# The low halves of three projection slots a layer move from VectorE to ScalarE and an adding load

**Profile.** The page is one execution under the profiler, slowest core; times in us unless marked ns, Lnnn a source line. Parts: engine busy times, 40 slices in busy tenths (PEclk is TensorE's granted clock), DMA queues, the critical chain, the costliest instruction groups (busy, mean ns, idle before and its releaser), DMA issues.

```text
span 1038.2 us, 21525 instructions
## 1 busy us (share of the span) xinstructions
PE 1020.0 (98%) x8546; PEld 840.4 (81%) x8546; DVE 899.9 (87%) x1795; ACT 550.4 (53%) x984; POOL 68.6 (7%) x90
## 2 busy tenths in 40 slices
PE   7999999999999999999999999999999999999997
PEld 5888895598888888888588888846888888888873
DVE  6999988987789999887989888988968989998766
ACT  5635455545667666435554463456546667654241
POOL 1000000011111220000000000000012111100000
PEclk9999999999999999999999999999999999999999
DMA  9621403255587883534413231224367787734222
GB/s 337 194 79 65 140 23 101 76 133 140 135 219 173 220 199 112 166 100 165 160 62 124 80 97 67 82 92 92 82 154 200 188 219 170 193 119 144 74 70 82
DMA packets 73748, 138.28 MB, mean 133 GB/s; under 512 B 8752, under 2 KB 9008, under 8 KB 73520
## 3 DMA queue, kind: packets, MB, share of 16 engines
q1 hardware_dynamic: 63280, 118.02, 34.7%
q0 software_dynamic: 10368, 18.88, 11.6%
HBM read 134.77 MB, written 2.10 MB: 132 GB/s over the span
## 4 chain that ended last, share of the span: by engine, by line
PE 86%; DVE 8%; DMA 2%; ACT 2%; issue 1%; SPq 1%; ACTq 0%; DVEq 0%
PE ps L806 32%; PE ps L698 31%; PE ps L875 12%; PE ps L902 4%; PE ps L702 3%; DVE ring L1717 3%; PE ps L1033 1%; DMA raw<-weights_dram 1%; DVE E L1881 1%; PE ps L1017 1%; ACT ring L1103 1%; DVE E L1833 1%; DMA xs<-x_dram 1%; PE ps L952 1%; SPq L634 0%
## 5 line engine op out<-in xcount | busy, mean ns | idle before, releaser
L1717 DVE SCALAR_TENSOR_TENSOR ring<-raw,ring 128x512 f16<-128x512 f32 (+2 forms) x368 | 323.6, 910 | 48.4 <-ACT ring L1103 48.3
L1103 ACT ACTIVATE ring<-raw 128x512 f16<-128x512 f32 (+2 forms) x368 | 281.6, 803 | 111.1 <-DVE raw L1682 58.5
L698 PE MATMUL ps<-hT,ring 128*128 128x256 f16 x1536 | 174.6, 273 | 0.0
L698 PEld LDWEIGHTS ps<-hT,ring 128*128 128x128 f16 x1536 | 149.9, 98 | 18.0
L806 PE MATMUL ps<-hT,ring 128*128 128x256 f16 x1296 | 153.9, 273 | 0.0
L806 PE MATMUL ps<-E,ring 128*128 128x256 f16 x1296 | 153.2, 273 | 0.0
L806 PEld LDWEIGHTS ps<-E,ring 128*128 128x128 f16 x1296 | 126.8, 98 | 14.7
L806 PEld LDWEIGHTS ps<-hT,ring 128*128 128x128 f16 x1296 | 126.8, 98 | 14.7
L698 PE MATMUL ps<-ring,hT 128*128 128x256 f16 x1152 | 133.3, 273 | 1.3 <-DVE hT L1841 1.2
L698 PEld LDWEIGHTS ps<-ring,hT 128*128 128x128 f16 x1152 | 112.0, 98 | 16.3 <-issue 1.9
L1881 DVE SCALAR_TENSOR_TENSOR E<-E,par 128x256 f32<-128x256 f32 x240 | 102.0, 477 | 0.2
(11 more groups left out here) (175 smaller groups left out, 1160.3 us busy)
## 6 DMA issues: line engine op xcount, KB each, us to landing
raw<-weights_dram SPq DMA_DIRECT2D x404, 256.0 KB, 3.6
raw<-weights_dram POOLq DMA_DIRECT2D x72, 256.0 KB, 5.2
gbc<-gains_dram SPq DMA_DIRECT2D x8, 512.0 KB, 6.3
xs<-x_dram SPq DMA_DIRECT2D x4, 512.0 KB, 7.0
U<-weights_dram SPq DMA_DIRECT2D x8, 256.0 KB, 8.0
out_dram<-xs SPq DMA_DIRECT2D x8, 256.0 KB, 2.0
cst<-consts_dram SPq DMA_DIRECT2D x1, 1296.0 KB, 12.5
bd<-pool_w_dram SPq DMA_DIRECT2D x8, 16.0 KB, 9.9
```

The source lines that it names most:

```text
L698: ins = mm(dst, st, mv_, start=first and i == 0, stop=last and i == 2, **kw)
L1103: return A(dst, src, ACT.Copy, scale=scale)
L1717: V.scalar_tensor_tensor(out=at[1], in0=src, scalar=W_SCALE, in1=at[0], op0=ALU.mult, op1=ALU.subtract).then_inc(lo_split, 1)
```

**Starting point.**

| | before |
|---|---|
| median of 3 runs | 1040.7 us |
| profiled execution, its own time | 1039.99 us |
| its span | 1038.2 us |
| TensorE matmul busy | 1020.0 us (98%) |
| VectorE busy | 899.9 us (87%) |
| ScalarE busy | 550.4 us (53%) |
| GpSimd busy | 68.6 us (7%) |
| low halves, VectorE, 368 instructions | 323.6 us |
| granted TensorE clock, mean | 0.999 |

**Computes.**

```python
for l in range(DEPTH):
    h = rms_norm(x, attn_pre_g[l])
    u = jnp.einsum('bsd,de->bse', h, w_in[l])
    u_conv, rq, rk, rv, rg, mq, mk, mv, u_pool = jnp.split(...)
    y = jnp.concatenate([conv_mixer(u_conv, ...), retention(rq, rk, rv, rg, ...),
                         moba_attention(mq, mk, mv), pool_mixer(u_pool, ...)], axis=-1)
    y = jnp.einsum('bse,ed->bsd', y, w_out[l])
    x = x + rms_norm(y, attn_post_g[l])
    h = rms_norm(x, ffn_pre_g[l])
    f = silu(h @ w_gate[l]) * (h @ w_up[l])
    x = x + rms_norm(f @ w_down[l], ffn_post_g[l])
```

**Change tried.** In slots 9, 11 and 14 of each layer (the last input slot, the second output slot, the first gate and up slot) VectorE makes no low halves. After the high halves of such a slot ScalarE writes minus the high half, scaled back to float32, to four spare places of `raw`. GpSimd issues one adding load from these four places to the slot's own four places in `raw`, which leaves there what the high half lacks. Later in its list ScalarE waits for that load and writes the four low halves from `raw`. All that waited for VectorE's count of low halves now waits for that of the engine which makes them.

```diff
+BY_ACT = [l * SLOTS + k for l in range(L) for k in (9, 11, 14)]
+
+def lo_value(count):
+    return count - sum(i // PARTS in BY_ACT for i in range(count))
...
+        def lo_done(count):
+            n = (count - 1) // PARTS
+            if n in BY_ACT:
+                return lo_act, PARTS * BY_ACT.index(n) + (count - 1) % PARTS + 1
+            return lo_split, lo_value(count)
...
                 if n >= NRAW + PARTS + EARLY:
-                    sp.wait_ge(lo_split, raw_freed(n - NRAW))
+                    sp.wait_ge(*lo_done(raw_freed(n - NRAW)))
...
             for i, n in enumerate(FAST_SLOTS):
+                if n % SLOTS == GU0 + FAST[0]:
+                    for k, m in enumerate(BY_ACT):
+                        if m // SLOTS == n // SLOTS:
+                            r = (PARTS * m - EARLY) % NRAW
+                            pool.wait_ge(neg_sb, PARTS * (k + 1))
+                            nc.gpsimd.dma_start(raw[:, r:r + PARTS, :], raw[:, NRAW:NRAW + PARTS, :],
+                                                accum_op=ALU.add).then_inc(neg_sum, 16)
...
                 for n in slots:
                     for part in range(PARTS):
                         split_hi_chunk(n, part)
+                    if n in BY_ACT:
+                        for part in range(PARTS):
+                            act.wait_ge(hi_split, PARTS * n + part + 1)
+                            copy(raw[:, NRAW + part, :], quad(n, part, 0), -1.0 / W_SCALE).then_inc(neg_sb, 1)
+
+            def rest_lo(n):
+                act.wait_ge(neg_sum, 16 * (BY_ACT.index(n) + 1))
+                for part in range(PARTS):
+                    copy(quad(n, part, 1), raw_home(PARTS * n + part)[0], W_SCALE).then_inc(lo_act, 1)
...
                 m_T_copy(l, 3)
                 m_stage(l, 1, 0)
+                rest_lo(z + 9)
                 split_hi(z + 10)
...
                 split_hi(z + 12)
                 m_stage(l, 1, 2)
+                rest_lo(z + 11)
                 split_hi(z + 13)
...
                 hi_of(ybuf, pool_y32, 6, l, 0, A_SCALE, pool_hi)
+                rest_lo(z + 14)
                 split_hi(z + 15)
...
-                split_lo(z + 9)
...
-                split_lo(z + 11)
...
-                split_lo(z + 14)
```

More of the change, by code:

```diff
@@ L383, in trunk_program @@
         lo_split = sem("lo_split")
+        lo_act = sem("lo_act")
+        neg_sb = sem("neg_sb")
+        neg_sum = sem("neg_sum")
         unit_done = sem("unit_done")
@@ L615, in _ @@
                 if n >= NRAW + PARTS + EARLY:
-                    sp.wait_ge(lo_split, raw_freed(n - NRAW))
+                    sp.wait_ge(*lo_done(raw_freed(n - NRAW)))
                 elif n >= NRAW + EARLY:
-                    sp.wait_ge(lo_split, raw_freed(n - NRAW - EARLY))
+                    sp.wait_ge(*lo_done(raw_freed(n - NRAW - EARLY)))
                 sp.dma_start(dst, weights[n, :, :]).then_inc(landed, 16)
@@ L622, in _ @@
                     if i >= 2:
-                        sp.wait_ge(lo_split, PARTS * FAST_SLOTS[i - 2] + 3)
+                        sp.wait_ge(lo_split, lo_value(PARTS * FAST_SLOTS[i - 2] + 3))
+                    if i % len(FAST) < 2:
+                        sp.wait_ge(lo_act, PARTS * len(BY_ACT) // L * (l + 1))
                     sp.dma_start(raw[:, x12_home(n // PARTS)[1], :], weights[n, :, :]).then_inc(x2_in[i % 2], 16)
@@ L720, in unit @@
                 if FIRST_OF[slot] == i and slot < DN0 and not by_parts:
-                    pe.wait_ge(lo_split, PARTS * (l * SLOTS + slot + 1))
+                    pe.wait_ge(*lo_done(PARTS * (l * SLOTS + slot + 1)))
                 wide = slot < OUT0 or GU0 <= slot < DN0
@@ L842, in dn_seven @@
                 first, last_ = p == DN_FAST[0], p == DN_FAST[-1]
-                pe.wait_ge(lo_split, PARTS * n + 2 * j + 2)
+                pe.wait_ge(*lo_done(PARTS * n + 2 * j + 2))
                 pe.wait_ge(s_lo, 2 * fS_no(l, p))
@@ L1658, in weight_sums @@
                 if step == 0:
-                    dve.wait_ge(lo_split, base)
+                    dve.wait_ge(lo_split, lo_value(base))
+                    if n % SLOTS == GU0 + FAST[0]:
+                        dve.wait_ge(lo_act, PARTS * len(BY_ACT) // L * (n // SLOTS + 1))
                     dve.wait_ge(x1_sum[i % 2], 16 * (i // 2 + 1))
@@ L1672, in dn_weight_sums @@
                     dve.wait_ge(landed, value)
-                dve.wait_ge(lo_split, PARTS * n + 2 * j)
+                dve.wait_ge(lo_split, lo_value(PARTS * n + 2 * j))
                 (b12, _, b22, b21), three = dn_raw(n, j)
```

**Estimate beforehand.** The prediction took TensorE to bound the kernel, busy 1020 of 1038.2 us. New TensorE waits of 6 to 12 us over two layers, less 1 to 2 us for a lighter VectorE, gave 1048 us, range 1040 to 1057.

**Outcome.** New time over old: 1.0206, so slower.

The changed kernel is slower: 1061.93 us, the median of 4 runs (1060.18 to 1064.22), beside 1040.83 us of the kernel before on the same chip. The ratio is 1.0206 with a 95% interval of 1.0194 to 1.0218, so about 21 us are lost.

The account below looks back on a forecast made before the run.

Parts of the forecast that it names:

- TensorE bounds the kernel and a lighter VectorE has little to win: Whole kernel: TensorE is busy 1020 of 1038.2 us; VectorE, 15 us lighter over six slots, already feeds it in time.
- The 1 to 2 us that I took off for a gain: Whole kernel: at most 1 to 2 us of VectorE's 15 us saving was expected to reach the end.
- Slot 9, ScalarE stands for the sum (the adding load) and TensorE waits: Slot 9, each layer: ScalarE stands 5 us, the attention copy comes 5 to 6 us late, TensorE waits 3 to 5 us.
- My estimate for the load, 9 to 10 us: Slot 9's 1 MB adding load: 6.7 us of transfer and some 3.5 us fixed, landing near 97 us.
- Slot 11, 0 to 2 us: Slot 11: repeats slot 9 nearer to slack, and its late release delays a later slot's load, 0 to 2 us.
- My sum of 6 to 12 us for two layers: Both layers: new TensorE wait from the slot terms, 6 to 12 us, before taking off 1 to 2 us.
- Slot 14, collected long after its sum, so nothing: Slot 14: its low halves are collected long after the adding load's sum, so it costs nothing.
- The opposite way, a quick sum and 1038 us: Rival: the 1 MB sum lands in 4 us, ScalarE hardly stands, TensorE's waits shorten, 1038 us; chance of faster 0.09.

**Why the prediction was right in its direction and wrong in its size.**

The prediction was 1048 us with a range of 1040 to 1057; the kernel took 1061.93 us. The main cause of the measured outcome: ScalarE's list is one fixed order, and the change put 24 copies a layer, 2.2 us for each group of four, and waits for an adding load of 7 to 9 us, ahead of results that TensorE needs at once. With the adding loads and the waits for them left out the kernel took 1051.15 us, 10.7 us over the kernel before: about half of the loss is the load, half is where the copies stand. Of those 10.7 us about 6.7 come at slot 14, by the times of the same matmuls in the two traces. Both with and without the loads the granted clock fell to 0.50, 1.2 GHz, at some of TensorE's pauses, which adds to them.

- **TensorE bounds the kernel and a lighter VectorE has little to win: right.** VectorE's busy time fell by 13 us, and no run shows a gain from it. With slot 9 alone moved and its adding load left out, VectorE had 5 us less to do, and the kernel still lost 2.0 us, just the two new waits of 0.76 and 1.20 us for ScalarE. The 1 to 2 us that I took off for a gain were not there.
- **Slot 9, ScalarE stands for the sum (the adding load) and TensorE waits, 6 to 10 us in two layers: right in the mechanism, in the amount partly by luck.** Forecast were negated copies until 87.6 us, a landing near 97, 5 us of standing and an attention copy 5 to 6 us late; the trace has 87.2, 96.86, 5.52 and 5.1. Slot 9 moved alone cost 8.8 us, and 2.0 without its load. I had the two layers alike, and they were not: of the 8.8 us about 6.6 fell in layer 0 and 2.2 in layer 1. In the changed kernel TensorE waited 4.29 us in layer 0 and 0.63 us in layer 1 for the scaled output of the convolution, which stands in ScalarE's list behind the eight copies; in layer 1 the load landed after 6.9 us in place of 9.3 and ScalarE stood 3.17 us. My estimate for the load, 9 to 10 us (its two parts, 6.7 and 3.5 us, make 10.2), fits the slower of the two. And the waits right behind the negated copies, 0.76 and 1.20 us, which I did not count, make up the 2.0 us that stay without the load.
- **Slot 11, 0 to 2 us: mis-sized.** My sum of 6 to 12 us for two layers counts this term once; counted for each layer, the sum would have been 6 to 14 us. Moved alone slot 11 cost 7.1 us, about 3.5 a layer. I saw that the places of slot 11 come free late and a later load with them, but not that VectorE goes through its list in order and stands for it: 4.91 us for slot 13's high halves in the changed kernel, and score maxima and rotations behind that. With slot 11 alone, 3.94 us of TensorE's new waits stand behind such late results and 1.75 us behind the negated copies.
- **Slot 14, collected long after its sum, so nothing: this is the step that failed most.** Moved alone it cost 8.0 us. I looked at the wait for the sum alone and not at the 2.2 us of negated copies, which stand right ahead of an attention copy that TensorE needs: 1.95 us of wait in layer 0 and 1.34 in layer 1, then 0.54 and 0.87 us behind the low halves. With the same copies put further back these four waits were gone and the kernel took 1043.82 us, 3.8 us over; layer 0 then cost nothing, and some 2.9 us of what was left came in layer 1, where VectorE stood 5.19 us for the gains' load, which is queued behind slot 14's late places.
- **No term for the clock.** In the changed kernel the stretch from 150 to 162 us ran at 0.50 of the clock in the middle, and the same matmuls took 11.04 us in place of 6.46: 4.6 us. The like stretch of layer 1 took 7.52 us in place of 6.13, and behind the wait at slot 9 three windows of 2 us had 0.77, 0.50 and 0.88, which is 1.7 us of full-speed time not granted. That makes 7 to 8 of the 24 us that this execution lost (its span is 1062.1 us in place of 1038.2), as an estimate from these rows; no run took the clock's fall away by itself. The four runs of the changed kernel point the same way: 1060.18 and 1060.58 us at mean clocks of 0.993 and 0.992, 1063.29 and 1064.22 us at 0.989 and 0.990.
- **The opposite way, a quick sum and 1038 us:** even with no sum at all it was 1051.15 us.

The three slots moved one at a time lose 8.8, 7.1 and 8.0 us, 23.9 us in sum beside 21 us for all together, so the losses nearly add up in total, and each slot has its own reason. Place by place they do not: in the profiled execution of the changed kernel about 11.7 us were lost at slot 14 and 3.8 at slot 11. There TensorE's pause from slot 11's late load stands five microseconds ahead of slot 14's, and the clock stayed at 0.50 for longer (152 to 160 us) than in the profiled execution of any kernel with one slot moved; that the one brought the other about is not shown.

**What to carry to other kernels.**

When work moves to an engine that is half idle, do not ask for its share of idle time but for what stands right behind each new piece in its list: the same eight copies and one adding load a layer cost 8 us over two layers in one place and, put further back, nothing in one of the layers. A wait put into such a list, and a buffer that comes free later, hold up all behind them, also on engines and queues that the change does not touch. Where TensorE is the bound, count a pause of it dearer than its length, since the clock may fall behind it.

**What the runs showed of the hardware that I had not expected.**

TensorE's clock fell to its lower level behind short pauses: after one of 1.34 us in layer 1 (slot 14 moved alone, 0.50 from 654 to 656 us), and after two of 1.33 and 2.08 us, five microseconds apart, in the changed kernel. It did not fall behind a pause of 1.95 us in layer 0 of the execution with slot 14 moved alone. With all three slots moved and the adding loads left out it was the other way round: the clock fell behind 1.95 us in layer 0 (0.50 from 146 to 148 us) and stayed at 1.00 behind 1.34 us in layer 1. Two runs of the kernel with slot 14 moved alone were 3.1 us or more longer than the other two, with a mean clock of 0.994 in place of 0.996 and 0.997.

The adding load within the chip's own memory took 1.4 times as long for four times the bytes: 1 MB landed after 6.9 to 9.3 us, median 7.2, beside 5.3 us for an adding load of 256 KB from HBM in the same kernel.
